# Attention in a two-layer trunk: four float32 value products of a batch put into two pairs

## The chip, the core and the metric

The kernel runs on one core of one Trainium2 chip. The metric is the device time of one execution in microseconds (us); lower is better. The core has five engines that run their own instruction streams and wait for each other by semaphores: TensorE (PE in the profile; its weight loads are PEld), VectorE (DVE), ScalarE (ACT), GpSimd (POOL) and SyncE (SP), which issues the DMAs.

## What is computed

The reference is a trunk of two layers over 1024 latent tokens and 128 context tokens. Layer 0 mixes by grouped attention beside a bidirectional mLSTM, layer 1 by a recurrent branch beside a gated linear attention; each layer ends with a squared-ReLU MLP. Only the attention of layer 0 is touched. For the latent tokens it has 8 query heads, 2 key heads, a head size of 64, and 256 cached keys ahead of the 1024 new ones:

```python
k_all = jnp.concatenate([jnp.swapaxes(ctx_k, 1, 2).astype(k.dtype), k], axis=1)
v_all = jnp.concatenate([jnp.swapaxes(ctx_v, 1, 2).astype(v.dtype), v], axis=1)
...
def one_block(qblk):
    s = jnp.einsum('bqkgd,bskd->bkgqs', qblk, k).astype(F32)
    p = jax.nn.softmax(s, axis=-1).astype(v.dtype)
    return jnp.einsum('bkgqs,bskd->bqkgd', p, v)
```

## The kernel before

The whole trunk is one program of stages; each engine's part of a stage is a function of its own, and semaphores order them. The attention stage is `att_tensor`, `att_scalar`, `att_vector` and `att_gpsimd`. Within each engine the order is the order in which its function issues; nothing reorders it.

**Tiling.** Work goes in 18 batches n. Batch n has token tile t = n // 2 (128 tokens) and key head g = n % 2; 4 query heads share the key head, so a batch has 4 x 128 = 512 columns. Batches 0 to 15 are latent and have 1280 keys in 10 key tiles (KT = 10); 16 and 17 are the context's, with one key tile. A step s is one key tile of one batch.

**One step.** Three engines share it:
- TensorE, `turned_scores`: two fp32r products (L2538, L2539) give the keys x queries scores less the maxima, in one of three PSUM banks. They wait until the exponents of three steps before are done.
- ScalarE, `exponent`: the exponent of the bank. For a "split" key tile it is taken twice, once as float32 into `prob` (L2599) and once rounded to fp32r into `p_high` (L2602); for a "whole" one only into `prob` (L2604). `prob` has three buffers: step s waits for the values of step s - 3. `p_high` has two: the second half waits for the values of the split tile two before.
- GpSimd, `low`: for a split tile p_low = prob - p_high (L2709).
- TensorE, `values`, two steps behind (BEHIND = 2): for a split tile three fp32r products (L2552 to L2554) of `p_high` and `p_low`; for a whole tile one float32 product (L2556), which shows as two instructions. They add up in one PSUM bank per batch; the first of a batch clears it.

Before, the split tiles are kt = 0, 2, 3, 5, 7, 8 and the whole ones 1, 4, 6, 9:

```python
SPLIT = [kt for kt in range(KT) if kt % 5 in (0, 2, 3)]
```

**Between the steps.** While batch n runs, TensorE also makes the scores of batch n + 1 for its maxima: one head each at kt = 1, 3, 5, 7 (`scores`, three products, L2517). VectorE reduces each to its maximum (L2647). Ahead of the turned scores of kt = 9 TensorE transposes the four maxima (`turn_maxima`, L2523), and VectorE casts them into `m_q` (L2654), for which the next batch's first step waits. ScalarE takes the inverse of the sums of batch n - 1 (`inverse`, L2609 and L2610) right behind the exponent of kt = 3 of batch n; VectorE then multiplies (`out`, L2661 and L2662), and GpSimd stores the result as two parts (`leave`, L2702 and L2704). GpSimd's order in batch n: the first three split tiles, the cast of queries for the next batch (L2696), `leave`, in batches 9 to 12 a piece of the output weights (L2734), in 13 and 14 a product of the gate (L3037), and the other three split tiles.

Of the kernel before, what the change touches and what calls it, by code (L numbers as in the profile page):

```python
# [18 lines left out]
P = 128  # L19
# [4 lines left out]
CTX = 8  # L24
# [49 lines left out]
def trunk(nc, A):  # L74
    st = ExitStack()
    with st:
# [36 lines left out]
        psum = st.enter_context(nc.psum_tensor("psum", [P, 8, 512], F32))  # L113
# [1746 lines left out]
        KT = KEYS // P  # L1860
# [11 lines left out]
        values_hl = attT("values_hl", [P, 6, KV, P + HD], F32R)  # L1872
# [4 lines left out]
        p_high, p_low = (att_split(n, [P, 2, 512], F32R) for n in ("p_high", "p_low"))  # L1877
# [479 lines left out]
        def mlqk_vector(dve, chain):  # L2357
# [60 lines left out]
            for v in range(TILES):  # L2418
# [10 lines left out]
                if v == SAMPLE_TILES - 1:  # L2429
# [8 lines left out]
        score_done, max_done, m_turned, m_kept, q_copied, st_done, exp_done, pv_done, inv_done, out_ready, att_high, att_low, v_laid, high_done, low_done = (  # L2438
            late_of(n) for n in ("score_done", "max_done", "m_turned", "m_kept", "q_copied", "st_done", "exp_done", "pv_done", "inv_done",
                             "out_ready", "att_high", "att_low", "v_laid", "high_done", "low_done"))  # L2440
# [8 lines left out]
        def batch(n):  # L2449

            return n // 2, n % 2

        def key_tiles(n):
            return 1 if n // 2 == CTX else KT

        def steps_to(n):

            return sum(key_tiles(m) for m in range(n))

        def maxima_to(n):  # L2460

            return 4 * min(n, 2 * CTX) + max(0, n - 2 * CTX)

        def step_of(s):

            n = next(n for n in range(BATCHES) if s < steps_to(n + 1))
            return n, s - steps_to(n)

        ALL_STEPS = steps_to(BATCHES)
        BEHIND = 2  # L2470

        SPLIT = [kt for kt in range(KT) if kt % 5 in (0, 2, 3)]
        WHOLE = [kt for kt in range(KT) if kt not in SPLIT]

        def is_split(s):
            n, kt = step_of(s)
            return n // 2 != CTX and kt in SPLIT

        SPLIT_STEPS = [s for s in range(ALL_STEPS) if is_split(s)]

        def splits_to(s):

            return sum(1 for r in SPLIT_STEPS if r < s)

        def m_slot(n):
            return n % 2

        def st_bank(s):
            return 3 + s % 3

        def o_bank(n):
            return 6 + n % 2

        def score_bank(n, u):

            return 3 if n == 0 and u % 2 else 0

        def att_tensor(pe):
            def scores(n, u):
                t, g = batch(n)  # L2500
                if n == 0:
                    if u >= 2:
                        pe.wait_ge(max_done, u - 1)
                elif t < CTX:
                    pe.wait_ge(max_done, 4 * n + u)
                    if u == 0:
                        pe.wait_ge(m_kept, n)
                else:
                    pe.wait_ge(m_kept, n)
                q = qS[:, 2 * u + g, t * P:(t + 1) * P]  # L2510
                if t == CTX:
                    mm = nc.tensor.matmul(psum[:, 0, u * P:(u + 1) * P], q, kS[:, g, 0, KEYS:KEYS + P], start=True, stop=True)
                    if u == 3:
                        mm.then_inc(score_done, 1)
                    return
                for c, (at, width) in enumerate(PARTS):
                    mm = nc.tensor.matmul(psum[:, score_bank(n, u) + c, 0:width], q, kS[:, g, 0, at:at + width], start=True, stop=True)  # L2517
                mm.then_inc(score_done, 1)

            def turn_maxima(n):  # L2520
                pe.wait_ge(max_done, maxima_to(n + 1))
                for u in range(4):
                    mm = nc.tensor.transpose(psum[:, 0, u * P:(u + 1) * P], neg_max[:, n % 2, u:u + 1].to_broadcast([P, P]), ident[:, :])  # L2523
                mm.then_inc(m_turned, 1)

            def turned_scores(n, kt):
                t, g = batch(n)
                s = steps_to(n) + kt
                if kt == 0:
                    pe.wait_ge(q_copied, n + 1)  # L2530
                    pe.wait_ge(m_kept, n + 1)
                if s >= 3:
                    pe.wait_ge(exp_done, s - 2)
                elif s:
                    pe.wait_ge(max_done, 4)
                at = KEYS if t == CTX else kt * P
                out = per_head(psum[:, st_bank(s), :])
                nc.tensor.matmul(out, kS[:, g, 0, at:at + P], qS[:, g::2, t * P:(t + 1) * P], start=True, stop=False)  # L2538
                nc.tensor.matmul(out, kS[:, g, 1, at:at + P], per_head(m_q[:, m_slot(n), :]), start=False, stop=True).then_inc(st_done, 1)  # L2539

            def values(s):
                n, kt = step_of(s)
                t, g = batch(n)
                pe.wait_ge(exp_done, s + 1)
                if s == 0:
                    pe.wait_ge(v_laid, len(SPLIT) + KT + 3)
                if kt == 0 and n >= 2:
                    pe.wait_ge(out_ready, n - 1)
                if is_split(s):
                    i, j = SPLIT.index(kt), splits_to(s) % 2  # L2550
                    pe.wait_ge(low_done, splits_to(s) + 1)
                    nc.tensor.matmul(psum[:, o_bank(n), :], values_hl[:, i, g, 0:P], p_high[:, j, :], start=(kt == 0), stop=False)  # L2552
                    nc.tensor.matmul(psum[0:HD, o_bank(n), :], values_hl[:, i, g, P:P + HD], p_high[:, j, :], start=False, stop=False, skip_group_check=True)
                    nc.tensor.matmul(psum[:, o_bank(n), :], values_hl[:, i, g, 0:P], p_low[:, j, :], start=False, stop=False).then_inc(pv_done, 1)  # L2554
                    return
                nc.tensor.matmul(psum[:, o_bank(n), :], values_1[:, len(WHOLE) if t == CTX else WHOLE.index(kt), g, :], prob[:, s % 3, :],  # L2556
                                 start=(kt == 0 or t == CTX), stop=(kt == key_tiles(n) - 1)).then_inc(pv_done, 1)

            for u in range(4):
                scores(0, u)  # L2560
            turn_maxima(0)
            for n in range(BATCHES):
                t = n // 2
                for kt in range(key_tiles(n)):
                    s = steps_to(n) + kt
                    if n < 2 * CTX - 1:
                        if kt == 9:
                            turn_maxima(n + 1)
                    elif n == 2 * CTX - 1:
                        if kt in (4, 9):  # L2570
                            turn_maxima(n + 1 + kt // 9)
                    turned_scores(n, kt)
                    if n < 2 * CTX - 1:
                        if kt in (1, 3, 5, 7):
                            scores(n + 1, kt // 2)
                    elif n == 2 * CTX - 1:
                        if kt in (1, 6):
                            for u in range(4):
                                scores(n + 1 + kt // 6, u)
                    if s >= BEHIND:  # L2580
                        values(s - BEHIND)
            for t in range(2):
                mixed_tensor(pe, 0, t)
            for s in range(ALL_STEPS - BEHIND, ALL_STEPS):
                values(s)
# [7 lines left out]
        def att_scalar(act, chain):  # L2593
# [18 lines left out]
            by_group = lambda a: a.rearrange("p (g n) -> p g n", g=KV)  # L2612
            for i, kt in enumerate(SPLIT):
                nc.scalar.activation(values_hl[:, i, :, 0:HD], by_group(vK[:, kt, :]), ACT.Copy).then_inc(v_laid, 1)
            for i, kt in enumerate(WHOLE):
                nc.scalar.activation(values_1[:, i, :, 0:HD], by_group(vK[:, kt, :]), ACT.Copy).then_inc(v_laid, 1)
            act.wait_ge(v_laid, len(SPLIT) + KT + 3)
            for n in range(BATCHES):
# [225 lines left out]
        def mixed_tensor(pe, l, t):  # L2844
            s, n = t % 2, out_nth(t)
            pe.wait_ge(mo_ready[s], n + 1)
            if n:
                pe.wait_ge(mo_low[s], n)
            if l == 0 and t in (2, 3):
                pe.wait_ge(exp_done, ALL_STEPS)  # L2850
            for b in range(4):
                mm = nc.tensor.transpose(psum[:, mixed_bank(l, t), b * P:(b + 1) * P], gated(l, t)[:, b, :], ident[:, :])
            mm.then_inc(mo_turned[s], 1)
# [1311 lines left out]
```

## Time and profile before

| | |
|---|---|
| median of three runs | 3169.49 us (3168.93 to 3170.43) |
| the profiled execution | 3170.64 us, its span 3168.9 us |
| TensorE busy in the span | 93% |
| VectorE, ScalarE, GpSimd busy | 66%, 39%, 45% |
| share of TensorE's products in the chain that ended last | 66% |
| attention stage | about 584 to 840 us of the span |

The page names instructions by line, engine and tile, as "L2556 PE MATMUL psum<-prob,values". A timeline row has the start in us from the span's start, the busy time, the engine, the line, the tiles with their shapes and how many instructions were merged into it; brackets give idle time of the engine ahead of it and what ended that. Products are pipelined: the time from one start to the next tells what one takes from the engine, and the busy time of one is longer.

### The profile page before, as it was taken

To read this page: it belongs to the slowest core of one execution; us is meant where nothing else is said; L and a number is where in the kernel's file an instruction comes from. 1 tells how busy PE (TensorE), PEld (TensorE's weight loads), DVE (VectorE), ACT (ScalarE), POOL (GpSimd) and SP (SyncE) were. 2 spreads that over 40 slices of the span, in tenths; PEclk is the share of its full clock that TensorE was granted. 3 is DMA by queue.
4 is the path that set the end of the run, shared out by engine and by line. 5 is a ranking of instruction groups with operands and counts; after the bars stand their busy time and mean duration, and the time that the engine had idled before them with its cause. 6 is when DMAs were issued, how large, how long until landed. Compare 5 with 4: busy or idle time off the path is not lost.

```text
span 3168.9 us, 41614 instructions
## 1 busy us (share of the span) xinstructions
PE 2937.2 (93%) x16152; PEld 2505.4 (79%) x16152; DVE 2091.2 (66%) x2546; ACT 1250.7 (39%) x2058; POOL 1417.1 (45%) x1002
## 2 busy tenths in 40 slices
PE   7999879899999999999999999869799999999998
PEld 3898747676679999978877898657688999978876
DVE  3689669554588544488877465488787544388886
ACT  2311046576653322233324476544353323233322
POOL 1211026466523444488861211156433534388870
PEclk9999979899999999999999999957699999999999
DMA  6466655100122323333152332422132232332341
GB/s 209 165 221 219 200 143 161 45 1 27 50 99 75 101 96 103 130 113 112 60 170 87 121 120 69 139 85 61 43 110 87 84 110 93 122 120 80 113 173 60
DMA packets 230803, 346.82 MB, mean 109 GB/s; under 512 B 32040, under 2 KB 124240, under 8 KB 230608
## 3 DMA queue, kind: packets, MB, share of 16 engines
q1 hardware_dynamic: 230608, 344.17, 32.6%
q8 instruction: 129, 2.11, 0.3%
q14 instruction: 66, 0.54, 0.1%
HBM read 259.18 MB, written 84.94 MB: 109 GB/s over the span
## 4 chain that ended last, share of the span: by engine, by line
PE 66%; DVE 13%; POOL 11%; issue 4%; ACT 3%; DMA 2%; SPq 1%; POOLq 0%; DVEq 0%; ACTq 0%
PE psum L980 18%; PE psum L1172 9%; PE psum L657 8%; POOL d_slot L1112 5%; PE psum L660 4%; PE psum L1277 3%; PE psum L1625 3%; PE psum L1154 2%; DVE mix_x L3108 2%; PE psum L427 2%; PE psum L3861 1%; PE psum L2884 1%; PE psum L2556 1%; DVE mix_v L3121 1%; PE psum L3280 1%
## 5 line engine op out<-in xcount | busy, mean ns | idle before, releaser
L1172 PE MATMUL psum<-d_slot 128*128 128x512 f32 x2016 | 465.0, 390 | 11.7 <-DVE yacc L1217 6.8
L1172 PEld LDWEIGHTS psum<-d_slot 128*128 128x128 f32 x2016 | 377.4, 188 | 95.2 <-DVE yacc L1217 8.5
L980 PE MATMUL psum<-AT,w_slot 128*128 128x288 f32 x2688 | 366.0, 295 | 4.8 <-POOL w_slot L945 4.8
L980 PEld LDWEIGHTS psum<-AT,w_slot 128*128 128x128 f32 x2688 | 359.5, 188 | 5.2 <-POOL w_slot L945 5.2
L1112 POOL TENSOR_TENSOR d_slot<-down_a,d_slot 128x512 fp32r<-128x512 f32 x168 | 300.8, 1814 | 71.7 <-ACT d_slot L1103 71.5
L592 POOL TENSOR_TENSOR WT<-RAW,WT 128x1024 fp32r<-128x1024 f32 (+3 forms) x30 | 105.8, 3553 | 452.6 <-ACT WT L581 452.6
L657 PE MATMUL psum<-WT,AT 128*128 128x512 f32 (+1 forms) x1296 | 280.7, 377 | 4.1 <-ACT stage L703 4.1
L980 PE MATMUL psum<-s_hi,w_slot 128*128 128x288 f32 x1344 | 269.1, 295 | 5.9 <-issue 4.4
L657 PEld LDWEIGHTS psum<-WT,AT 128*128 128x128 f32 x1296 | 230.7, 190 | 47.0 <-ACT stage L703 4.3
L945 POOL TENSOR_TENSOR w_slot<-RAW,w_slot 128x512 fp32r<-128x512 f32 x112 | 156.0, 1404 | 224.1 <-ACT w_slot L941 224.1
L980 PEld LDWEIGHTS psum<-s_hi,w_slot 128*128 128x128 f32 x1344 | 215.3, 188 | 7.2 <-issue 5.2
L2884 PE MATMUL psum<-WT,AT 128*128 128x512 f32 x864 | 205.7, 397 | 2.0 <-POOL WT L3051 2.0
L1438 DVE SCALAR_TENSOR_TENSOR hid<-hid 128x576 f32<-128x576 f32 x112 | 133.3, 1190 | 112.1 <-ACT hid L1357 109.2
L284 DVE SCALAR_TENSOR_TENSOR ada_acc<-ada_raw,silu_c,ada_acc 128x512 f32<-128x512 f32 x252 | 186.4, 815 | 20.0 <-DMA ada_raw<-ada_w 20.0
L980 PE MATMUL psum<-s_lo,w_slot 128*128 128x288 f32 x672 | 198.3, 295 | 0.0
L2884 PEld LDWEIGHTS psum<-WT,AT 128*128 128x128 f32 x864 | 163.0, 190 | 37.9 <-POOL WT L3051 2.5
L1103 ACT ACTIVATE d_slot<-down_a 128x1024 fp32r<-128x1024 f32 x84 | 89.0, 1060 | 252.3 <-PE psum L1172 140.3
L945 POOL TENSOR_TENSOR w_slot<-t,w_slot 128x512 fp32r<-128x512 f32 x84 | 128.2, 1527 | 122.1 <-ACT w_slot L941 122.1
L660 PE MATMUL psum<-AT,WT 128*128 128x384 f32 (+1 forms) x936 | 170.5, 341 | 0.0
L703 ACT ACTIVATE stage<-psum 128x512 f32<-128x512 f32 (+3 forms) x93 | 49.5, 532 | 303.6 <-PE psum L657 200.5
L660 PEld LDWEIGHTS psum<-AT,WT 128*128 128x128 f32 (+1 forms) x936 | 159.9, 184 | 7.7 <-issue 0.5
L2647 DVE TENSOR_REDUCE stats<-psum 128x1 f32<-128x1280 f32 x64 | 95.4, 1491 | 101.2 <-PE psum L2517 101.1
(452 smaller groups left out, 6167.0 us busy)
## 6 DMA issues: line engine op xcount, KB each, us to landing
RAW<-ffn_w SPq DMA_DIRECT2D x40, 1024.0 KB, 6.6
ada_raw<-ada_w SPq DMA_DIRECT2D x36, 1024.0 KB, 6.8
hidden<-hid SPq DMA_DIRECT2D x56, 576.0 KB, 3.3
down_a<-hidden SPq DMA_DIRECT2D x48, 512.0 KB, 5.9
RAW<-ffn_w SPq DMA_DIRECT2D x48, 512.0 KB, 7.1
RAW<-w_in_even SPq DMA_DIRECT2D x5, 2048.0 KB, 8.0
RAW<-w_in_odd SPq DMA_DIRECT2D x5, 2048.0 KB, 8.2
mix_x<-x_all SPq DMA_DIRECT2D x18, 512.0 KB, 3.3
```

Source lines behind the costliest of these rows:

```text
L284: nc.vector.scalar_tensor_tensor(acc, w, c, acc, ALU.mult, ALU.add).then_inc(ada_part, 1)
L592: ins = nc.gpsimd.tensor_tensor(WT[:, g % 2, 1, sl], RAW[:, sl], WTf[:, g % 2, 0, sl], ALU.subtract)
L657: mm = nc.tensor.matmul(psum[:, s, 0:width], AT[:, a, k, rows_], wt(g, b, width)[:, k, :], start=first, stop=last)
L660: mm = nc.tensor.matmul(psum[0:feats, s, 0:TB], wt(g, a, width)[:, k, cols_], AT[:, b, k, s * TB:(s + 1) * TB], start=first, stop=last)
L945: nc.gpsimd.tensor_tensor(w_slot[p][:, 1, :, :], w_source(p, g), w_slot[p][:].bitcast(F32)[:, 0, :, :], ALU.subtract).then_inc(f_low, 1)
L980: mm = nc.tensor.matmul(psum[:, bank + b, 0:HB], w_slot[p][:, w, k, :], TOKENS[p][x][:, k, b * HB:(b + 1) * HB], start=(begins and k == 0 ...
L1112: ins = nc.gpsimd.tensor_tensor(d_slot[n % 3][:, part, 1, k, :], src[:, k, :], d_slot_f[n % 3][:, part, 0, k, :], ALU.subtract)
L1172: mm = nc.tensor.matmul(psum[:, D_RING[q % 3] + pair % 2, :], slot[:, 0, x, k, pair * P:(pair + 1) * P], slot[:, 1, w, k, :], start=(k == ...
L1277: mm = nc.tensor.matmul(psum[:, DOWN_BANK[n % 8], :], H1[:, 1 - g % 2, a, m, (u // 2) * P:(u // 2 + 1) * P], w2[b][:, m, (u % 2) * 512:(u ...
L1438: nc.vector.scalar_tensor_tensor(h, h, 0.0, h, ALU.max, ALU.mult).then_inc(h_ready, 1)
L2647: nc.vector.tensor_reduce(neg_max[:, n % 2, u:u + 1], psum[:, b:b + 3, :].rearrange("p b n -> p (b n)")[:, 0:KEYS], AX.X, ALU.max, negate= ...
L2884: mm = nc.tensor.matmul(psum[:, 2 * s + h, :], AT[:, a, k, t * P:(t + 1) * P], wt(8 * l + N_GROUPS + h, b, 512)[:, k, :], start=(k == 0 an ...
```

## The change

Split are now kt = 2, 3, 4, 7, 8, 9, whole are 0, 1, 5, 6, so that the whole tiles stand in two pairs of neighbours. The number of either is as it was. `is_first` is true for the first tile of a pair; its values are not issued two steps behind, but three, directly ahead of those of the second. The transposes of the next maxima are issued at the end of step kt = 8 and not at the start of kt = 9. In batch 15, which is ahead of the context's, they stay at kt = 4 and 9. The flags that mark the first and last product of the PSUM sum move with the tiles: the first is now a float32 product, the last the third product of a split tile. ScalarE, VectorE and GpSimd have the same code, and take the new tiles from the lists.

```diff
-        SPLIT = [kt for kt in range(KT) if kt % 5 in (0, 2, 3)]
+        SPLIT = [kt for kt in range(KT) if kt % 5 > 1]
...
+        def is_first(s):
+
+            if s < 0:
+                return False
+            n, kt = step_of(s)
+            return n // 2 != CTX and kt in WHOLE and kt + 1 in WHOLE
...
-                    if n < 2 * CTX - 1:
-                        if kt == 9:
-                            turn_maxima(n + 1)
-                    elif n == 2 * CTX - 1:
+                    if n == 2 * CTX - 1:
                         if kt in (4, 9):
                             turn_maxima(n + 1 + kt // 9)
                     turned_scores(n, kt)
...
-                    if s >= BEHIND:
+                    if s >= BEHIND and not is_first(s - BEHIND):
+                        if is_first(s - BEHIND - 1):
+                            values(s - BEHIND - 1)
                         values(s - BEHIND)
+                    if n < 2 * CTX - 1 and kt == 8:
+                        turn_maxima(n + 1)
```

TensorE, from the turned scores of key tile 2 of the first batch to its first float32 product, before:

```order
L2538 MATMUL psum<-qS,kS 128x512
L2539 MATMUL psum<-m_q,kS 128x512
L2552 MATMUL psum<-p_high,values_hl 128x512
L2553 MATMUL psum<-p_high,values_hl 64x512
L2554 MATMUL psum<-p_low,values_hl 128x512
L2538 MATMUL psum<-qS,kS 128x512
L2539 MATMUL psum<-m_q,kS 128x512
L2517 MATMUL psum<-kS,qS 128x512 x2
L2517 MATMUL psum<-kS,qS 128x256
L2556 MATMUL psum<-prob,values_137 128x512
```

And the same place after:

```order
L2545 MATMUL psum<-qS,kS 128x512
L2546 MATMUL psum<-m_q,kS 128x512
L2545 MATMUL psum<-qS,kS 128x512
L2546 MATMUL psum<-m_q,kS 128x512
L2524 MATMUL psum<-kS,qS 128x512 x2
L2524 MATMUL psum<-kS,qS 128x256
L2563 MATMUL psum<-prob,values_137 128x512 x2
```

The values of key tile 0 left the place behind tile 2's turned scores and stand, as one float32 product, directly ahead of tile 1's.

ScalarE, from the exponent of key tile 3 of the second batch (two halves) to that of tile 5, with the inverse of the first batch in between, before:

```order
L2599 ACTIVATE prob<-psum 128x512
L2602 ACTIVATE p_high<-psum 128x512
L2609 ACTIVATE att_r<-psum 64x512
L2610 ACTIVATE att_r<-att_r 64x512
L2604 ACTIVATE prob<-psum 128x512
L2599 ACTIVATE prob<-psum 128x512
L2602 ACTIVATE p_high<-psum 128x512
```

And after, to tile 6:

```order
L2607 ACTIVATE prob<-psum 128x512
L2610 ACTIVATE p_high<-psum 128x512
L2617 ACTIVATE att_r<-psum 64x512
L2618 ACTIVATE att_r<-att_r 64x512
L2607 ACTIVATE prob<-psum 128x512
L2610 ACTIVATE p_high<-psum 128x512
L2612 ACTIVATE prob<-psum 128x512 x2
```

Behind the inverse stood a whole tile's one exponent; now a split tile's two stand there, and the whole tiles 5 and 6 follow.

## Rows read from the trace of the kernel before

**Rows 1.** Busy time by stretch: us, busy of each engine, clock, DMA, GB/s.

```profile
core 0: us, PE busy (x) PEld busy (x) DVE busy (x) ACT busy (x) POOL busy (x), PEclk, DMA share, GB/s
...
680.00:696.00 16.00, 16.00 (x67) 11.31 (x66) 8.52 (x8) 12.04 (x22) 10.31 (x11) 1.00 0.00 1
...
744.00:760.00 16.00, 14.45 (x60) 10.01 (x59) 6.78 (x6) 9.41 (x18) 11.03 (x10) 1.00 0.00 1
```

**Rows 2.** Timeline, VectorE: casts of the maxima, four of fifteen.

```profile
598.14 0.69 DVE L2654 CAST m_q<-psum 64x512 fp32r<-64x512 f32 x1 [0.97 <-PE psum L2523]
...
718.06 0.69 DVE L2654 CAST m_q<-psum 64x512 fp32r<-64x512 f32 x1 [0.90 <-PE psum L2523]
...
785.25 0.69 DVE L2654 CAST m_q<-psum 64x512 fp32r<-64x512 f32 x1 [2.69 <-PE psum L2523]
...
816.65 0.69 DVE L2654 CAST m_q<-psum 64x512 fp32r<-64x512 f32 x1 [1.62 <-PE psum L2523]
```

**Rows 3.** Timeline, TensorE: transposes, a float32 product, and what follows.

```profile
687.45 0.60 PE L2523 MATMUL psum<-ident,stats 128*128 128x128 f32 x4
...
688.12 0.39 PE L2539 MATMUL psum<-m_q,kS 128*128 128x512 f32 x1
...
694.28 1.02 PE L2556 MATMUL psum<-prob,values 128*128 128x512 f32 x2
...
695.37 0.40 PE L2539 MATMUL psum<-m_q,kS 128*128 128x512 f32 x1
695.60 0.40 PE L2552 MATMUL psum<-p_high,values_hl 128*128 128x512 f32 x1
...
696.76 0.74 PE L2517 MATMUL psum<-kS,qS 128*128 128x512 f32 x3
697.33 0.40 PE L2552 MATMUL psum<-p_high,values_hl 128*128 128x512 f32 x1
```

**Rows 4.** Timeline, a batch with a weight piece: GpSimd, then TensorE.

```profile
743.17 0.61 POOL L2696 CAST m_q<-qS 64x512 fp32r<-64x512 f32 x1
...
744.00 0.40 POOL L2702 CAST AT<-att_x 128x256 fp32r<-128x256 f32 x1 [0.22 <-DVE att_x L2662]
...
744.48 0.74 POOL L2704 TENSOR_TENSOR AT<-att_x,AT 128x256 fp32r<-128x256 f32 x1
...
745.17 2.37 POOL L2734 TENSOR_TENSOR WT<-RAW,WT 128x1024 fp32r<-128x1024 f32 x1
...
747.51 2.51 POOL L2709 TENSOR_TENSOR p_low<-prob,p_high 128x512 fp32r<-128x512 f32 x2
748.91 0.47 PE L2552 MATMUL psum<-p_high,values_hl 128*128 128x512 f32 x1 [1.55 <-POOL p_low L2709]
```

**Rows 5.** Timeline, TensorE, start of the program: a run of float32 products.

```profile
29.19 7.03 PE L227 MATMUL psum<-col_first,silu_c 128*2 128x512 f32 x16
```

**Rows 6.** Timeline, end of the stage: ScalarE released by a float32 product.

```profile
836.26 1.02 PE L2556 MATMUL psum<-prob,values 128*128 128x512 f32 x2
...
837.32 0.59 ACT L2609 ACTIVATE att_r<-psum 64x512 f32<-64x512 f32 x1 [0.26 <-PE psum L2556]
```

**Rows 7.** Timeline, ScalarE and GpSimd: tile 5's exponents; then exponent, inverse, exponent.

```profile
685.31 0.58 ACT L2599 ACTIVATE prob<-psum 128x512 f32<-128x512 f32 x1
...
685.79 0.59 ACT L2602 ACTIVATE p_high<-psum 128x512 fp32r<-128x512 f32 x1
...
686.46 1.27 POOL L2709 TENSOR_TENSOR p_low<-prob,p_high 128x512 fp32r<-128x512 f32 x1 [1.78 <-ACT p_high L2602]
...
694.40 0.59 ACT L2602 ACTIVATE p_high<-psum 128x512 fp32r<-128x512 f32 x1
...
696.30 0.60 ACT L2604 ACTIVATE prob<-psum 128x512 f32<-128x512 f32 x1
```

**Rows 8.** Timeline, TensorE, start of the stage: two turned-score products in a row.

```profile
584.62 0.63 PE L2538 MATMUL psum<-qS,kS 128*128 128x512 f32 x1
585.05 0.63 PE L2539 MATMUL psum<-m_q,kS 128*128 128x512 f32 x1
```

More of the change, by code:

```diff
@@ L2551, in values @@
                     pe.wait_ge(low_done, splits_to(s) + 1)
-                    nc.tensor.matmul(psum[:, o_bank(n), :], values_hl[:, i, g, 0:P], p_high[:, j, :], start=(kt == 0), stop=False)
+                    nc.tensor.matmul(psum[:, o_bank(n), :], values_hl[:, i, g, 0:P], p_high[:, j, :], start=False, stop=False)
                     nc.tensor.matmul(psum[0:HD, o_bank(n), :], values_hl[:, i, g, P:P + HD], p_high[:, j, :], start=False, stop=False, skip_group_check=True)
-                    nc.tensor.matmul(psum[:, o_bank(n), :], values_hl[:, i, g, 0:P], p_low[:, j, :], start=False, stop=False).then_inc(pv_done, 1)
+                    nc.tensor.matmul(psum[:, o_bank(n), :], values_hl[:, i, g, 0:P], p_low[:, j, :], start=False, stop=(kt == KT - 1)).then_inc(pv_done, 1)
                     return
```

## The prediction

> **What bounds the kernel now.** I read the busy time by stretch first. In a plain stretch of the attention stage TensorE is busy without a gap, while ScalarE is busy 12.04 us and GpSimd 10.31 us of 16 [rows 1]. The casts of the maxima (L2654) come once a batch and give the period: eight batches in 718.06 - 598.14 = 119.92 us, 14.99 each; then four in 67.19 (16.80 each) and two in 31.40 (15.70 each) [rows 2].
>
> The TensorE rows show what fills 14.99 us. Starts of fp32r products with 512 columns are 0.23 us apart (695.37 to 695.60), a scores group takes 0.57 (696.76 to 697.33), and from the start of a float32 value product to the second product behind it pass 694.28 to 695.37 = 1.09 us; one fp32r product takes 0.23 of that, so the float32 one costs 0.86 [rows 3]. A batch has 20 products of turned scores and 18 of split values (38 x 0.23 = 8.74), four scores groups (2.28), four float32 products (3.44) and four transposes (687.45 to 688.12 less 0.23 = 0.44 [rows 3]): 14.90. All else has 0.09. So a plain batch is TensorE's own work, end to end.
>
> The 16.80 us batches hold another limit. There GpSimd does a weight piece of 2.37 us (L2734) ahead of the fourth subtraction, and TensorE stands 1.55 us for it, at key tile 5 [rows 4].
>
> **What the change does, part by part.** I call ts4 the two products of turned scores of key tile 4, v4 its value product or products; times are us behind f, the start of v0.
>
> *Fewer float32 runs.* Runs per batch fall from four to two; the number of products of each kind stays. If crossing from one kind to the other cost time, it would be in the 0.86. But a long run of float32 passes takes 7.03 us for 16 [rows 5], 0.44 a pass with its tail, and 0.88 for the two passes of a product: no less than the 0.86 paid amid fp32r products. The price of a crossing is not shown by itself; its bounds are 0 and the 0.09 us of a batch that no row above accounts for. Half of the runs: 0 to 0.05 us a batch, 0.7 us in all. I take 0, the row being nearest to it. The first-product flag moving off key tile 0, and the last-product flag to key tile 9, cost nothing: same instructions.
>
> *The maxima.* The transposes issued ahead of ts9 now stand behind the values of the step before, which is the same place. Ahead of them stand ts8 and two float32 products (2.18 us after the last scores group) instead of v5, ts8 and one (0.69 + 0.46 + 0.86 = 2.01). The reduction they wait for has 0.17 us more. No cost, no gain.
>
> *Putting v0 off.* Here a wait comes in. exp(3), the exponent of key tile 3, waits until v0 is done, because tile 3 takes tile 0's buffer of three. Before, v0 stood one step earlier. Now:
> - a float32 product lets ScalarE go 1.06 us after its start (836.26 to 837.32) [rows 6]; exp(3) begins at 1.06;
> - its second half follows 0.48 later (685.31 to 685.79) [rows 7]: 1.54;
> - behind it on ScalarE stands the inverse of the batch before; from a second half to the next exponent pass 694.40 to 696.30 = 1.90 [rows 7]: exp(4) begins at 3.44;
> - tile 4 was whole, and its value product needed that one exponent. Now it is split: from its first half to the end of GpSimd's subtraction pass 685.31 to 686.46 + 1.27 = 2.42 [rows 7]: 5.86;
> - from the end of a subtraction to the product that waited: the two subtractions that begin at 747.51 take 2.51, so the first ends near 748.77; the next product starts at 748.91 and the one behind it must wait as well, so I count 0.2 [rows 4]: v4 can start at 6.06.
>
> TensorE itself would be there after v0, v1 (1.72), ts4, v2, ts5 (1.61), scores (0.57), v3 and ts6 (1.15): 5.05. So it stops **1.0 us at v4**, in each batch that has an inverse (1 to 15). Behind v4 on its queue stand all later products; nothing can pass. The chain starts at v0 of the same batch, so the stop comes again each batch and isn't worked off. v3 is just in time: its subtraction ends at 1.06 + 2.42 = 3.48, TensorE arrives at 3.90.
>
> *The last tile.* Tile 9 is split too. The second half of exp(9) waits for v7, two splits back. With g the start of v7: its last product starts at g + 0.46 and ends 0.40 later, plus 0.04 as in [rows 6]: 0.90; from the second half to the end of the subtraction 686.46 + 1.27 - 685.79 = 1.94 [rows 7]; plus 0.2: v9 can start at g + 3.04. TensorE arrives after v7, ts0, v8, ts1 and scores: 0.69 + 0.46 + 0.69 + 0.46 + 0.57 = 2.87. A stop of 0.17, with 0 and 0.2 as ends; I take **0.1**.
>
> *GpSimd's weight pieces.* The subtraction behind them is now that of tile 7, used at step 9, not tile 5, used at step 7. tile 4's ends at 5.86; then the cast (0.61), the two output pieces (0.40, 0.74) and the weight piece (2.37) [rows 4] with 0.1 of gaps: 10.1; the subtraction 1.27, then 0.2: v7 can start at 11.57. TensorE arrives at v4 6.06 + 0.69, ts7 and scores 1.03, ts8 0.46, v5 and v6 1.72, transposes 0.44, ts9 0.46 = 10.86. A stop of 0.7 where 1.8 was lost; the 0.1 at v9 then goes. The pieces of 1.28 us in the two later batches no longer stop TensorE (tile 7 would be ready near 10.3).
>
> *The sum.* Between the first and the last of the fifteen casts before: 119.92 + 67.19 + 31.40 = 218.51 [rows 2]. After: ten batches of 14.99 + 1.0 + 0.1 = 16.09 and four of 14.99 + 1.0 + 0.7 = 16.69, since the stop now falls behind the cast of its batch: 160.9 + 66.8 = 227.7. Difference +9.2. The first batch has no inverse: 0. In the last sample batch a stop of up to 1.0 at v4 stands against one that goes and against VectorE's chain to the context batches: 0 to 1.0, taken 0.5. In all +9.7. The profiled execution took 3170.64 us (span 3168.9); 3180.3 for it. The median of the runs lies 1.15 lower: **3179.2**. Ends: stops at v4 of 0.8 to 1.4 give +5 to +15, 3174.5 to 3184.5.
>
> What follows the stage is not shortened: its first products wait for the same chain, which moves along.
>
> *A rule against this change.* While TensorE stood 1.55 us in each batch from 744 to 760, the granted clock stayed 1.00, which is 2.4 GHz [rows 1]. The Trainium skill (TensorE: Matmul & The Clock Gate, "A second HAM failure mode: psum-queue depth-cycling") says that short idles between groups of matmuls, from cycling through PSUM banks, can make the clock swing between its two levels. The trace speaks against it here; what it would cost is the third rival.
>
> **The rivals.**
> - *No stop at v4.* The subtraction of tile 4 comes in time: that needs the chain from v0 to be 1.0 us shorter than its rows, for instance if exponents and inverse overlap more where they stand closer. Speaks for it: ScalarE is idle a quarter of the time [rows 1]. Against: the inverse stands in order between exp(3) and exp(4), and 1.90 is measured at that spot. Then ten batches of 14.99 and four of 15.69: 212.7, that is -5.8: 3163.7, and about 3161 if the weight pieces hide as well. It decides from a chain under 5.05.
> - *Half the stop.* If the chain is 0.5 shorter, ten batches gain 0.5 and four go from 16.80 to 16.2: +5.0 - 2.4 = +2.6: 3172.
> - *The clock falls.* At 1.2 GHz the starts of fp32r products are 0.43 apart (584.62 to 585.05) [rows 8] against 0.23, so one batch at the lower level costs 14.99 x 0.43 / 0.23 - 14.99 = 13 us: 3192 with one such batch.
>
> **How the numbers follow.** Two runs of this kernel can be told apart from about 0.2%, 6.3 us. Forecast 0.78 (nearly all above 3175.8), no stop 0.10 (0.07 of it faster by over 0.2%, 0.03 within), half the stop 0.10 (within), the clock 0.02. So faster 0.07, same 0.14 (with 0.01 from the forecast's low end), slower 0.79. The range 3171 to 3186 holds the forecast's own and the half stop.
>
> **What would show it.** In the trace after: casts 16.1 us apart in plain batches; a TensorE wait of about 1 us in front of v4, put down to GpSimd's p_low; exp(3) released by v0; float32 pairs of 1.72 us, then the usual 0.23. No such wait, or casts at 15.0, would make the forecast wrong; pairs shorter than 1.72 would show a hidden price of crossing; a granted clock under 1.00 the third rival.

## The result, and the profile after

The changed kernel takes 3188.24 us (median; 3186.28 to 3190.94), the kernel before 3169.21 us on the same chip: a ratio of 1.0063, with a 95% interval of 1.0046 to 1.0081. The forecast was 3179.2 with a range of 3171 to 3186. So it is slower, as forecast, but by 19.0 us where 9.7 had been summed, and 2 us outside the range. A second set of executions of the same kernel (e7 below) has a median of 3186.11, at the end of the range.

| | before | after | forecast for after |
|---|---|---|---|
| median, us | 3169.21 | 3188.24 | 3179.2 |
| span of the profiled execution, us | 3168.9 | 3186.5 | |
| plain batch, us | 14.99 | 16.39 | 16.09 |
| batch with a weight piece, us | 16.80 | 16.92 | 16.69 |
| second to sixteenth cast of the maxima, us | 218.51 | 231.60 | 227.7 |
| stage, from the first maxima to the first output product, us | 258.5 | 273.7 | |

The period of a batch is read from the same casts as in [rows 2]. Timeline of the kernel after, VectorE (start, duration, engine, line, tiles; in brackets the idle time before it and what ended it):

```profile
599.85 0.69 DVE L2662 CAST m_q<-psum 64x512 fp32r<-64x512 f32 x1 [1.13 <-PE psum L2530]
...
747.36 0.69 DVE L2662 CAST m_q<-psum 64x512 fp32r<-64x512 f32 x1 [1.05 <-PE psum L2530]
...
815.05 0.69 DVE L2662 CAST m_q<-psum 64x512 fp32r<-64x512 f32 x1 [1.06 <-PE psum L2530]
831.45 0.69 DVE L2662 CAST m_q<-psum 64x512 fp32r<-64x512 f32 x1 [1.06 <-PE psum L2530]
```

Nine plain batches take 747.36 - 599.85 = 147.51 us, the four with weight pieces 67.69, and one more plain batch 16.40. The busy time of the first stretch of [rows 1], kernel after:

```profile
680.00:696.00 16.00, 15.14 (x62) 10.28 (x62) 7.08 (x8) 11.02 (x19) 9.05 (x9) 1.00 0.01 2
```

TensorE (the second number) was busy 16.00 of 16 in this stretch before and is busy 15.14 now; the granted clock is 1.00 in both kernels, the higher level. So the batch is no longer TensorE's own work end to end. Where it stands shows on its timeline in one plain batch of the kernel after:

```profile
684.37 0.74 PE L2524 MATMUL psum<-kS,qS 128*128 128x512 f32 x3
685.03 0.47 PE L2559 MATMUL psum<-p_high,values_hl 128*128 128x512 f32 x1
685.34 0.40 PE L2560 MATMUL psum<-p_high,values_hl 128*64 128x512 f32 x1
...
686.50 0.40 PE L2546 MATMUL psum<-m_q,kS 128*128 128x512 f32 x1
686.76 0.85 PE L2524 MATMUL psum<-kS,qS 128*128 128x512 f32 x3
687.45 1.88 PE L2563 MATMUL psum<-prob,values 128*128 128x512 f32 x4
...
689.40 0.39 PE L2546 MATMUL psum<-m_q,kS 128*128 128x512 f32 x1
...
692.29 0.40 PE L2546 MATMUL psum<-m_q,kS 128*128 128x512 f32 x1
...
693.54 0.47 PE L2559 MATMUL psum<-p_high,values_hl 128*128 128x512 f32 x1 [0.85 <-POOL p_low L2717]
```

An unhindered product starts 0.23 us behind the one ahead, a scores group takes 0.58 (0.57 in [rows 3]). A product that waited shows 0.47 instead of 0.40 and its follower 0.31 behind it, 0.08 more than 0.23; I count that as part of the stop. Three stops are seen:
- **at v4**, the last row: 693.54 - 692.29 - 0.23 + 0.08 = **1.10 us**;
- **at v9**, the second row, behind the scores group at 684.37: 0.66 - 0.58 + 0.08 = **0.16**;
- **at the scores of the second head** (686.76): 0.26 - 0.23 and then 0.69 instead of 0.58 until v0: **0.14 to 0.15**.

They sum to 1.40, and 14.99 + 1.40 = 16.39, so the three stops are the whole difference of the periods. The pair of float32 products takes 689.40 - 687.45 - 0.23 = 1.72, twice 0.86.

### The profile page after: what moved, and what is told of

Same layout as the page of the kernel before. It is cut to its first block, busy times and chain, and to the rows that moved or that the text cites. A ratio compares the mean times of both kernels' runs of the same rounds, so it can differ in the third digit from the quotient of the medians.

```text
span 3186.5 us, 41629 instructions
## 1 busy us (share of the span) xinstructions
PE 2947.6 (93%) x16152; PEld 2504.9 (79%) x16152; DVE 2091.9 (66%) x2546; ACT 1249.4 (39%) x2058; POOL 1416.8 (44%) x1002
## 4 chain that ended last, share of the span: by engine, by line
PE 65%; DVE 13%; POOL 12%; issue 4%; ACT 3%; DMA 2%; SPq 0%; POOLq 0%; DVEq 0%; ACTq 0%
PE psum L980 18%; PE psum L1172 8%; PE psum L657 8%; POOL d_slot L1112 6%; PE psum L660 4%; PE psum L1277 3%; PE psum L1625 3%; PE psum L1154 2%; DVE mix_x L3116 2%; PE psum L427 2%; PE psum L2563 1%; PE psum L3869 1%; PE psum L2892 1%; DVE mix_v L3129 1%; PE psum L3288 1%
## 5 line engine op out<-in xcount | busy, mean ns | idle before, releaser
L2717 POOL TENSOR_TENSOR p_low<-prob,p_high 128x512 fp32r<-128x512 f32 x96 | 123.8, 1292 | 105.9 <-ACT p_high L2610 105.7
```

Source lines behind the costliest of these rows:

```text
L2717: nc.gpsimd.tensor_tensor(p_low[:, j % 2, :], prob[:, s % 3, :], p_high[:].bitcast(F32)[:, j % 2, :], ALU.subtract).then_inc(low_done, 1)
```

## The experiments

Each run is timed beside the kernel before on the same chip. The columns of the table: the two periods and the stage as above; the end of the stage, from the cast of the last maxima to the first output product; the granted clock in the last 10 us of the stage (1.00 is the higher level, 0.50 the lower); all in us and from one profiled execution each; and the ratio of the times to the kernel before with its interval.

| kernel | plain | weight piece | stage | end | clock | ratio |
|---|---|---|---|---|---|---|
| before | 14.99 | 16.80 | 258.5 | 5.20 | 1.00 | |
| after | 16.39 | 16.92 | 273.7 | 5.05 | 1.00 | 1.0063 [1.0046, 1.0081] |
| e1, nothing put off | 15.65 | 16.11 | 264.3 | 5.90 | 0.83 | 1.0017 [1.0008, 1.0026] |
| e2, second pair alone put off | 15.64 | 16.12 | 263.3 | 6.12 | 0.83 | 1.0023 [1.0014, 1.0032] |
| e3, inverse one step earlier | 15.56 | 16.04 | 263.7 | 6.05 | 0.83 | 1.0026 [1.0015, 1.0037] |
| e10, e1 and e3 together | 15.59 | 16.03 | 263.3 | 5.84 | 0.83 | 1.0026 [1.0016, 1.0035] |
| e5, before with the maxima moved | 15.00 | 16.81 | 258.6 | 5.20 | 1.00 | 1.0000 [0.9991, 1.0008] |
| e6, after with scores earlier | 16.26 | 16.72 | 273.0 | 6.12 | 0.83 | 1.0047 [1.0033, 1.0061] |
| e7, after a second time | 16.39 | 16.94 | 275.9 | 7.17 | 0.66 | 1.0054 [1.0041, 1.0067] |
| e8, before a second time | 14.99 | 16.80 | 258.5 | 5.21 | 1.00 | 1.0001 [0.9992, 1.0010] |
| e4, before with weight pieces later | 15.00 | 15.22 | 252.0 | 5.22 | 1.00 | 0.9994 [0.9985, 1.0002] |
| e9, e4 a second time | 15.00 | 15.23 | 252.0 | 5.21 | 1.00 | 0.9984 [0.9975, 0.9993] |

**e1: nothing put off.** The split tiles and the maxima stay as in the kernel after.

```diff
-            return n // 2 != CTX and kt in WHOLE and kt + 1 in WHOLE
+            return False
```

> The changed kernel with its new split tiles (2, 3, 4, 7, 8, 9), but no value product put off: each stands two steps behind, as before the change. Theory A (the exponent of tile 3 waits for the put-off v0, and inverse and tile 4's exponents queue behind it): exp(3) starts some 0.6 us earlier against the products, so the stop at v4 falls from 1.1 to about 0.45 us and the 0.15 us at the scores of head 1 goes; 0.17 at v9 stays; plain period about 15.6 us against 16.39 and 14.99; 2 to 6 us over the kernel before the change. Rival B (the cost is the three split tiles in a row, wherever v0 stands): the period stays near 16.4, about +19 us.

Measured: 3173.34 us, plain batch (737.01 - 596.20) / 9 = 15.65 us. Putting off costs 0.74 us of the 1.40 in a plain batch; the other 0.66 comes without it. Timeline of e1: VectorE; then v0 on TensorE, ScalarE and TensorE in one batch:

```profile
596.20 0.70 DVE L2662 CAST m_q<-psum 64x512 fp32r<-64x512 f32 x1 [1.12 <-PE psum L2530]
...
737.01 0.69 DVE L2662 CAST m_q<-psum 64x512 fp32r<-64x512 f32 x1 [1.05 <-PE psum L2530]
...
663.29 1.02 PE L2563 MATMUL psum<-prob,values 128*128 128x512 f32 x2
...
664.81 0.60 ACT L2607 ACTIVATE prob<-psum 128x512 f32<-128x512 f32 x1 [0.24 <-PE psum L2546]
...
667.20 0.60 ACT L2607 ACTIVATE prob<-psum 128x512 f32<-128x512 f32 x1
...
669.19 0.40 PE L2546 MATMUL psum<-m_q,kS 128*128 128x512 f32 x1
669.80 0.48 PE L2559 MATMUL psum<-p_high,values_hl 128*128 128x512 f32 x1 [0.21 <-POOL p_low L2717]
```

v0 starts at 663.29 here, so tile 0's buffer is free near 663.29 + 1.06 = 664.35 (an estimate with the 1.06 of [rows 6]); but exp(3), the first ScalarE row, starts at 664.81 and is released by its own scores (L2546). The buffer is no longer the last wait. From exp(3) to exp(4) still pass 2.39 us, and v4 stands 669.80 - 669.19 - 0.23 + 0.08 = 0.46. So the inverse and the split of tile 4 alone are late by half a us; the put-off adds 0.64 at this place. Most of the rest of the 0.66 us is a stop of 0.19 at v9.

**e2: the second pair alone put off** (tiles 5 and 6).

```diff
-            return n // 2 != CTX and kt in WHOLE and kt + 1 in WHOLE
+            return n // 2 != CTX and kt == 5
```

> The changed kernel with only the second pair (tiles 5 and 6) put together; v0 stands two steps behind again. Theory A: only the first pair costs, so this is within 1 us of the kernel in which nothing is put off, period about 15.6. Rival C (a float32 pair itself costs or saves time on TensorE): over 2 us slower, or faster, than that kernel; 0.1 us a batch would show as 1.5 us.

Measured: 3175.63 us. Timeline of e2, VectorE:

```profile
597.57 0.69 DVE L2662 CAST m_q<-psum 64x512 fp32r<-64x512 f32 x1 [1.14 <-PE psum L2530]
...
738.33 0.69 DVE L2662 CAST m_q<-psum 64x512 fp32r<-64x512 f32 x1 [1.06 <-PE psum L2530]
```

140.76 / 9 = 15.64, the period of e1 within 0.01. The second pair costs nothing, and it gains nothing either: four float32 runs per batch in e1, three in e2, and no difference. A crossing between the kinds of product has no price that these runs can show. What the put-off costs in a batch comes from the first pair. The medians of e1 and e2 are 2.3 us apart where less than 1 was expected, with e2 the slower, though its stage is the shorter by 1.0: the intervals overlap, so the medians don't tell the two apart, and the periods are equal. The difference of the stages lies in the first batch (16.48 us in e1, 15.23 in e2), which begins at the lower clock in every profile and has it for longer in e1.

**e3: the inverse behind exp(2) instead of exp(3)**, everything else as in the kernel after.

```diff
-                    if kt == 3 and n:
+                    if kt == 2 and n:
                         inverse(n - 1)
```

> The changed kernel with the inverse of the batch before placed behind the exponent of tile 2, not of tile 3; both pairs stay. Theory A: ScalarE does the inverse while it waits for v0 anyway, so tile 4's exponents start about 1.2 us earlier; the stop at v4 falls from 1.1 to under 0.3 us, the plain period from 16.39 to about 15.5, and the time to 3 to 7 us over the kernel before the change. Rival B: the period stays near 16.4.

Measured: 3173.94 us. Timeline of e3, VectorE, then ScalarE (the first row of the inverse, and exp(3) behind it) and TensorE in one batch:

```profile
599.27 0.69 DVE L2662 CAST m_q<-psum 64x512 fp32r<-64x512 f32 x1 [1.13 <-PE psum L2530]
...
739.33 0.69 DVE L2662 CAST m_q<-psum 64x512 fp32r<-64x512 f32 x1 [1.05 <-PE psum L2530]
...
682.89 0.59 ACT L2617 ACTIVATE att_r<-psum 64x512 f32<-64x512 f32 x1
...
684.16 0.60 ACT L2607 ACTIVATE prob<-psum 128x512 f32<-128x512 f32 x1
...
686.11 0.74 PE L2524 MATMUL psum<-kS,qS 128*128 128x512 f32 x3
686.77 0.47 PE L2559 MATMUL psum<-p_high,values_hl 128*128 128x512 f32 x1
...
687.77 0.40 PE L2546 MATMUL psum<-m_q,kS 128*128 128x512 f32 x1
688.01 0.47 PE L2559 MATMUL psum<-p_high,values_hl 128*128 128x512 f32 x1
```

140.06 / 9 = 15.56: 0.83 off the batch with every product still put off. At v4 (688.01) the stop is 0.24 - 0.23 + 0.08 = 0.09 instead of 1.10; at v3 (686.77) there is now one of 0.66 - 0.58 + 0.08 = 0.16. Two edits thus work on the stop of 1.10 from two sides: with v0 in its old place 0.46 of it is left, with the inverse out of the chain 0.09. So the chain v0, exp(3), inverse, exp(4), subtraction, v4 is shown, not only argued.

**e10: e1 and e3 together.**

> The changed kernel with no value product put off and the inverse one step earlier on ScalarE (behind the exponent of step 2): what stays of the change is the set of split tiles 2, 3, 4, 7, 8, 9 and the place of the maxima. Without the put-off alone a plain batch took 15.645 us, with stops of 0.46 at tile 4, 0.19 at tile 9. By the theory that the stop at tile 4 is there too the chain exponent, inverse, exponent, subtraction: it goes, 15.645 - 0.46 = 15.2 us (15.15 to 15.3) a plain batch, the stage 257 to 260 us. By the rival that three split tiles in a row bind GpSimd's subtractions whatever the inverse does: 15.5 to 15.65.

Measured: 3176.42 us, (738.87 - 598.59) / 9 = 15.59: my theory fell here, and the rival's number came. Timeline of e10, VectorE and TensorE:

```profile
598.59 0.70 DVE L2662 CAST m_q<-psum 64x512 fp32r<-64x512 f32 x1 [1.13 <-PE psum L2530]
...
738.87 0.69 DVE L2662 CAST m_q<-psum 64x512 fp32r<-64x512 f32 x1 [1.06 <-PE psum L2530]
...
685.42 0.73 PE L2524 MATMUL psum<-kS,qS 128*128 128x512 f32 x3
686.22 0.48 PE L2559 MATMUL psum<-p_high,values_hl 128*128 128x512 f32 x1
```

v3 now stands 0.80 - 0.58 + 0.08 = 0.30 us where v4 stood 0.46; the same count gives 0.10 at v4 and 0.19 at v9, 0.59 in all. The inverse takes its time wherever it is; ahead of exp(3) it makes the subtraction of tile 3 late, behind it that of tile 4. With three split tiles in a row and the inverse at either of these two places, 0.6 us a batch stays; since the move of the maxima is free (e5), that is the price of the new set of split tiles.

**e5: the kernel before, with the maxima moved.**

```diff
-                    if n < 2 * CTX - 1:
-                        if kt == 9:
-                            turn_maxima(n + 1)
-                    elif n == 2 * CTX - 1:
+                    if n == 2 * CTX - 1:
...
                         values(s - BEHIND)
+                    if n < 2 * CTX - 1 and kt == 8:
+                        turn_maxima(n + 1)
```

> The kernel before with one part of the change alone: the next maxima are turned behind the values of step 6 (tile 6, at step 8) instead of ahead of the turned scores of step 9. Tiles and put-off stay as before. By the theory that the maxima move is free: plain batch 14.99 us, 14.9 to 15.1, and the attention stage 258.5 us from the first maxima to the first output product, within 1 us. By the rival that a part of the 0.65 us which the run without any put-off still loses per plain batch comes from the new place of the maxima: 15.1 to 15.6, and the stage 2 to 8 us longer.

Measured: 3169.16 us, plain batch 15.00, stage 258.6. The move is free, as forecast.

**e6: scores of the first head at step 0**, all else as after.

```diff
-                        if kt in (1, 3, 5, 7):
+                        if kt in (0, 3, 5, 7):
```

> The changed kernel with one index changed: the scores of the next batch's first head are issued at step 0 instead of step 1, one step ahead of their place, so that the values of step 8 and one more pair of turned scores stand between them and the scores of the second head. By the theory that the second head's scores wait 0.15 us for VectorE's reduction of the first head: that wait goes, plain batch 16.39 - 0.15 = 16.24 us (16.2 to 16.3), the stage some 2 us shorter than 273.6. By the rival that those 0.15 us are only the room that the stop for tile 4 leaves: it grows by as much, plain batch 16.39 as before.

Measured: 3180.30 us. Timeline of e6, VectorE, and TensorE at the scores of the second head:

```profile
596.31 0.69 DVE L2662 CAST m_q<-psum 64x512 fp32r<-64x512 f32 x1 [1.12 <-PE psum L2530]
...
742.63 0.69 DVE L2662 CAST m_q<-psum 64x512 fp32r<-64x512 f32 x1 [1.05 <-PE psum L2530]
...
666.07 0.39 PE L2546 MATMUL psum<-m_q,kS 128*128 128x512 f32 x1
666.30 0.74 PE L2524 MATMUL psum<-kS,qS 128*128 128x512 f32 x3
666.88 1.88 PE L2563 MATMUL psum<-prob,values 128*128 128x512 f32 x4
```

146.32 / 9 = 16.26, 0.13 less, and the group now starts 0.23 behind the product ahead of it and takes 0.58: the stop is gone. Its cause was VectorE's reduction of the first head's scores, which lie in the same banks. Over the fourteen batches that is 2.1 us; the first batch (16.38 against 16.04) and the end of the stage, at a lower clock here (6.12 against 5.05), gave most of it back, so the stage is 273.0. The median lies 5.8 us under that of e7, more than the 2.9 us between the stages explain.

**e7 and e8: the kernels after and before, a second profile of each.**

> The changed kernel unaltered, a second profiled execution. By the theory that the difference of 17.6 us in the span is the stage's (13 us from the second to the fifteenth batch, 0.7 in the first, about 1 in the tail) and that the rest is spread between executions: the stage again 273.6 us within 0.5, plain batch 16.39, while the start of the stage and the time behind it move by one to three us either way. By the rival that the change lengthens the work behind the stage: that part is again over 1 us longer than in the kernel before.

> The kernel before unaltered, a second profiled execution, beside e7. By the theory: stage 258.5 us within 0.5, plain batch 14.99 us; the start of the stage (581.6 us in the first profile) and the time behind it (2328.8 us) spread by one to three us. By the rival: both repeat within half a us.

Measured: 3186.11 and 3168.75 us. The plain batches repeat (16.39, 14.99), and so does the stretch of fourteen (231.68, 218.48). The stage does so for before (258.5) but not for after (275.9 where 273.6 within 0.5 was expected), since its end falls in a time of lower granted clock. Behind the stage after takes 2.7 us more than before (2331.8 and 2329.1), as the rival had it, and before repeats within about half a us there and at its start; the account in the next section weighs this. Stretches of e7: us, busy time of PE, PEld, DVE, ACT, POOL, then the granted clock:

```profile
844.00:854.00 10.00, 7.25 (x25) 4.35 (x24) 7.32 (x8) 4.93 (x12) 6.27 (x5) 0.85 0.03 5
854.00:864.00 10.00, 10.00 (x37) 7.08 (x35) 3.61 (x8) 5.54 (x9) 2.64 (x5) 0.81 0.42 152
```

A mean of 0.85 is part of the stretch at the lower level and the rest at the higher. It fell in the context batches, where TensorE was busy 7.25 of 10 us and stood 2.0 us ahead of the last turned scores; in the first profile of after the same stretch, with the same wait, has 1.00.

The first profile of after is the exception, as the column of the clock shows: in all six others with the new split tiles the clock falls at the end of the stage, in none of the five with the old ones. The last 10 us of the stage in the kernel before, in the kernel after (first profile) and in e3, and TensorE's wait in e7:

```profile
830.00:840.00 10.00, 8.04 (x34) 4.69 (x33) 6.36 (x9) 4.60 (x10) 3.82 (x5) 1.00 0.25 91
...
846.30:856.30 10.00, 6.67 (x31) 4.14 (x30) 6.42 (x7) 4.44 (x8) 5.23 (x6) 1.00 0.25 89
...
835.80:845.80 10.00, 7.24 (x25) 4.52 (x24) 5.42 (x6) 3.43 (x6) 4.92 (x5) 0.83 0.31 109
...
851.58 0.76 PE L2545 MATMUL psum<-qS,kS 128*128 128x512 f32 x1 [1.97 <-POOL m_q L2704]
```

By the column of the end this costs 0.8 to 2.1 us (5.84 to 7.17 against 5.05). With the old tiles TensorE stands 1.3 us at that place, with the new ones 2.0. That the longer wait lets the clock fall is likely, but not shown: the first profile of after has the wait too, and its clock stays.

**e4 and e9: the kernel before, with the fourth subtraction issued ahead of the weight piece.**

```diff
                 leave(n - 2)
+                if key_tiles(n - 1) > 1:
+                    low(steps_to(n - 1) + SPLIT[3])
...
-                    for kt in SPLIT[3:]:
+                    for kt in SPLIT[4:]:
```

> The kernel before the change with one edit: in batches 9 to 14 GpSimd's weight piece or gate product stands behind the fourth subtraction (tile 5) and not ahead of it. If TensorE's stops of 1.55 us at v5 in these batches come from that order alone, and the next subtraction (tile 7) has the slack: periods of 16.80 and 15.70 fall to about 15.0 to 15.3, and the time by 5 to 8 us. Rival: the stop moves to v7, and the time stays within 2 us.

> The kernel before with the fourth subtraction issued ahead of GpSimd's weight piece in the four batches that have one (the same kernel as in the run e4_weights_later), a second time with its own profile. The stage was 6.5 us shorter there (252.0 against 258.5), while the medians differed by 2 us only. By the theory that what lies outside the stage moves by a few us between executions and hid it: the stage again 252.0 within 0.5, and the median this time 3 to 7 us below before. By the rival that the work behind the stage gives 4 us back each time: median 1 to 3 us below before, and the time behind the first output product again near 2331 us, where before has 2329.

Measured: 3166.38 and 3164.95 us. Timeline of e9, VectorE over three batches with weight pieces:

```profile
735.05 0.69 DVE L2654 CAST m_q<-psum 64x512 fp32r<-64x512 f32 x1 [0.90 <-PE psum L2523]
...
780.74 0.69 DVE L2654 CAST m_q<-psum 64x512 fp32r<-64x512 f32 x1 [0.90 <-PE psum L2523]
```

The batch is 15.23 instead of 16.80: of the stop of 1.55 in [rows 4] all but 0.2 was the order on GpSimd. The next two batches, where ScalarE also computes a gate ahead of tile 7's exponents, take 15.67 us each, with a stop of 0.6 at v7; 15.0 to 15.3 was expected. The stage is 6.5 us shorter both times, the medians only 2 (5 to 8 had been expected) and 3.2; e9 is faster than the kernel before (0.9984, up to 0.9993), e4 by itself isn't told apart. Where the rest of the 6.5 goes stays open: in e4 and e9 the stage began at 584.6 and 583.6 us, in before and e8 at 581.6 and 581.1, though the program is the same up to there; the time behind it is 2331.3 in e4 and 2327.6 in e9, so the rival of e9, a loss behind the stage each time, did not hold.

## Why the prediction was right and wrong

- **What bounds the kernel before**: right. TensorE's own 14.90 us; e5 and e8 repeat 15.00 and 14.99.
- **Float32 runs and crossings at nothing**: right, by the pair of 1.72 us and by e2.
- **Maxima at nothing**: right (e5).
- **The stop at v4**: the mechanism is right, each link is in the trace. Timeline of the kernel after, ScalarE and GpSimd behind v0 (687.45):

```profile
688.57 0.60 ACT L2607 ACTIVATE prob<-psum 128x512 f32<-128x512 f32 x1 [1.01 <-PE psum L2563]
...
689.68 0.59 ACT L2617 ACTIVATE att_r<-psum 64x512 f32<-64x512 f32 x1
...
690.96 0.60 ACT L2607 ACTIVATE prob<-psum 128x512 f32<-128x512 f32 x1
...
692.12 1.28 POOL L2717 TENSOR_TENSOR p_low<-prob,p_high 128x512 fp32r<-128x512 f32 x1 [1.10 <-ACT p_high L2610]
```

  exp(3) at 1.12 (forecast 1.06), exp(4) at 3.51 (3.44), the subtraction ends at 5.95 (5.86), v4 is unhindered from 6.17 (6.06); TensorE arrives at 5.07 (5.05). So 1.10 for 1.0. Its heading was too narrow, though: under "putting v0 off" I counted a stop of which 0.46 stands without any put-off (e1) and belongs to the split of tile 4. The sum didn't suffer by it.
- **The stop at v9**: computed 0.17, taken 0.1, measured 0.16. I rounded away what the rows gave.
- **A stop not in the sum**: the scores of the second head, 0.15 a batch. With v0 moved behind them, only v9 and two pairs of turned scores stand between the two scores groups, and the reduction of the first head (1.49 us) is just late. I followed the put-off product to its readers, and not the gap that it left ahead of the next waiting product. In the first batch the same stop is larger, since no v9 of a batch ahead stands between the two scores groups there. Kernel after, TensorE:

```profile
588.42 0.39 PE L2546 MATMUL psum<-m_q,kS 128*128 128x512 f32 x1
589.35 0.85 PE L2524 MATMUL psum<-kS,qS 128*128 128x512 f32 x3 [0.54 <-DVE stats L2655]
```

  0.93 - 0.23 + 0.11 = 0.81 us, where the forecast had 0 for this batch; it became 0.7 longer (16.04 against 15.35). Part of it runs at the lower clock, so this difference is not the stop's alone.
- **Batches with a weight piece**: forecast 16.69, measured 16.92. Kernel after, TensorE in one of them:

```profile
764.34 0.39 PE L2546 MATMUL psum<-m_q,kS 128*128 128x512 f32 x1
764.92 0.47 PE L2559 MATMUL psum<-p_high,values_hl 128*128 128x512 f32 x1 [0.20 <-POOL p_low L2717]
```

  The stop at v7 is 764.92 - 764.34 - 0.23 + 0.08 = 0.43 for the forecast 0.7, but one at v8 (0.1, not in the sum) and those at v9 (0.1, taken as gone), at the scores (0.2) and at v4 (1.1) stand beside it: 1.93 us over 14.99.
- **The tail**: forecast 0.5, measured 24.89 - 23.48 = 1.4 from the sixteenth cast to the first output product, with the clock at 1.00. Most of it is VectorE's six instructions on h_sum between the context batches, 7.89 us against 6.77. Kernel after, VectorE, then GpSimd:

```profile
841.42 1.77 DVE L3080 TENSOR_TENSOR psum<-h_sum 128x512 f32<-128x512 f32 x1
...
843.83 0.72 DVE L3080 TENSOR_TENSOR psum<-h_sum 128x512 f32<-128x512 f32 x1
...
841.08 1.55 POOL L2717 TENSOR_TENSOR p_low<-prob,p_high 128x512 fp32r<-128x512 f32 x1 [1.10 <-ACT p_high L2610]
...
847.32 3.39 POOL L2717 TENSOR_TENSOR p_low<-prob,p_high 128x512 fp32r<-128x512 f32 x2 [0.69 <-ACT p_high L2610]
```

  The same line takes 1.77 beside a subtraction and 0.72 where there is none, and GpSimd's two subtractions take 3.39 instead of 2.52. The subtractions moved, so other instructions meet; that this makes the difference is argued from the rows, not tested. The Trainium skill (SBUF — State Buffer, "Who interferes with whom") says that a VectorE instruction with two SBUF inputs and a GpSimd instruction that reads SBUF contend for a port that only one of them can hold; these rows (1.77 against 0.72, 3.39 against 2.52) agree with it.
- **The clock**: within the batches the rival fell. With a stop of 1.1 us in each the granted clock stays 1.00 from the second batch to the last. By the rule that I weighed (the Trainium skill, TensorE: Matmul & The Clock Gate, "A second HAM failure mode: psum-queue depth-cycling") it could have swung; no run here shows that within the batches. At the end of the stage a weaker form of the rival came: in e7 and five other runs with the new tiles the clock falls there, for 0.8 to 2.1 us and not for a whole batch's 13.
- **The other rivals**: no stop at v4, and half of it, both fell with 1.10.

The account, by the two first profiles: forecast +9.7; +3.9 more in the fourteen batches (ten times 0.30, four times 0.23), +0.7 in the first, +0.9 in the tail: +15.2 in the stage. Another 2.4 us lie outside it (1.0 ahead, 1.4 behind): +17.6 in the span. The medians say +19.0, and +17.4 for e7 against e8.

Two steps failed. The first is the list of stops: the one that was found was sized to a tenth, the one at the scores was left out, that at v9 rounded down, and a tenth that comes ten times is one us. The first batch was put at 0 and the tail at 0.5, and they measured 0.7 and 1.4. The range was made from the stop at v4 alone. With the measured sizes the sum is +15.2 and the forecast 3184.7, which is still inside the range. The second is that all work outside the stage was put at nothing ("its first products wait for the same chain, which moves along"). For these 2.4 us, and for about 1 us more in the medians, no cause is shown. The work there is the same. After was longer than before behind the stage both times (1.4 and 2.7 us). But e4 and e9, one kernel, differ by 3.7 us there; the other kernels with the new tiles take 2326.1 to 2330.2 us, those with the old ones 2324.6 to 2331.3. So neither the change nor the spread between executions is shown as the cause.

## What to carry to other kernels

When a product is put off, follow both ends: who waits for it (its buffer, and through that an in-order engine with other work in its queue), and what now stands closer together in the gap that it left. Where a stop comes once a batch, sum every one that the rows give, the small ones too, without rounding; and ask what the stop would be with only one of the edits in, before giving it to the other. An edit that takes off a wait at one reader of a chain can move a part of it to another reader: with the inverse earlier and nothing put off, 0.46 us at tile 4 became 0.30 at tile 3 and 0.10 at tile 4. And look at the end of a stage in more than one profile: there the first profile of this change was the exception.

## What the runs showed of the hardware

- Float32 products between fp32r ones cost 0.86 us singly or in pairs: 15.65 and 15.64 us a batch with four and with three runs.
- The same VectorE instruction on 128x512 float32 takes 0.72 or 1.77 us; the long one stood beside a subtraction on GpSimd.
- From the second batch on the clock stays at its higher level, with a stop of 1.1 us in each batch of 16.4. At the end of the stage, with TensorE waiting 2.0 us, it falls in six of seven profiles (means of 0.83 and 0.66 in the last 10 us), with 1.3 us in none of five. Behind the stage it dips by other amounts in each execution: 0.83 in one stretch of 10 us (before), 0.83, 0.94 and 0.89 in three (after). That these dips make the 1.4 us behind the stage is likely but not shown.
- The start of the stage repeats within 1.0 us where a kernel was profiled twice (581.6 and 581.1 before, 582.7 and 582.0 after, 584.6 and 583.6 in e4 and e9), but lies between 578.6 and 584.6 over the nine kernels here, with the same program ahead of it.
